# Two-layer hybrid decoder: six weight slots, a third sample state, narrow pooling on GpSimd, and an even recurrence

## The edit

- The ring of weights has six slots instead of seven (8 KB a partition each).
- The recurrence of a tile starts every six projection groups (before: at 0, 5, 10, 16 of 24).
- The gate products `tmp4` have two pairs of buffers, taken in turn by tile; VectorE waits for GpSimd's use two tiles back instead of one.
- The bfloat16 sample states `Sinb` have three buffers instead of two, and are cast two steps ahead instead of one.
- The pooling groups with windows 2 and 4 run on GpSimd with buffers of their own; VectorE keeps the windows 8 and 16. All four groups are placed beside the `vv` steps.
- Layer 0's `vS` and first three `v` steps are placed between the transposes of the first five tiles; the transposes of the woven tiles come one step later.
- `vtkS` moves to another address, so its wait names a later sample store.

```diff
-NSLOT = 7
+NSLOT = 6
...
-            n = base + (5 * j if last else (0, 5, 10, 16)[j])
+            n = base + (5 * j if last else 6 * j)
...
         for i in range(1, 4):
-            slots.put(n + 4 + i, ("T", "i", 0, t + i - 1), ("hx", "i", 0, t + i))
-        slots.put(n + 8, ("T", "i", 0, t + 3))
+            if i > 1:
+                slots.put(n + 4 + i, ("T", "i", 0, t + i - 2))
+            slots.put(n + 4 + i, ("hx", "i", 0, t + i))
+        slots.put(n + 8, ("T", "i", 0, t + 2))
+        slots.put(n + 9, ("T", "i", 0, t + 3))
...
-            out += [("vv", l, b, g)] + ([("pl", l, b, 3 - g // 2)] if g % 2 == 0 else [])
+            out += [("vv", l, b, g)] + ([("pl", l, b, 3 - g // 2), ("pl", l, b, 1 - g // 2)] if g % 2 == 0 else [])
...
-            out += [("u", l, b, g)] + ([("pl", l, b, 1 - g // 2)] if g % 2 == 0 else [])
+            out += [("u", l, b, g)]
...
+    early = [("vS", 0, 0)] + [("v", 0, 0, 0, j) for j in range(3)]
     for t in range(5):
         out += [("norm", "i", 0, t + 2)] if t < 3 else []
         out += [("hx", "i", 0, t + 1)] if t < 4 else []
         out += [("T", "i", 0, t)]
+        if t == 0:
+            out.append(("layer", 0))
+        if 1 <= t < 4:
+            out.append(early[t - 1])
     for l in range(DEPTH):
-        out.append(("layer", l))
-        first = gla_main(l, 0)
+        if l:
+            out.append(("layer", l))
+        first = [st for st in gla_main(l, 0) if st not in early[:3]]
...
-    tmp4 = [sba("tmp4_%d" % i, [128, 4, 128], F32, 69 + 2 * i) for i in range(2)]
+    tmp4 = [[sba("tmp4_%d%d" % (p, i), [128, 4, 128], F32, (69, 101)[p] + 2 * i) for i in range(2)] for p in range(2)]
...
-    Sinb = [sba("Sinb%d" % i, [128, 2, 256], BF16, 96 + i) for i in range(2)]
+    Sinb = [sba("Sinb%d" % i, [128, 2, 256], BF16, (96, 97, 105)[i]) for i in range(3)]
...
+                if t >= 2:
+                    dve.wait_ge(*at("H4m", l, t - 2, h2))
                 if t:
-                    dve.wait_ge(*at("H4m", l, t - 1, h2))
                     dve.wait_ge(*full(("N", l, t - 1, h2)))
...
+        def narrow_pool(l, b, g):
+
+            src, dst = xf[:, g, :], OBC[b % 2][:, g, :]
...
+            G.tensor_tensor(out=pq[0][:, 1:527], in0=src[:, 1:527], in1=src[:, 0:526], op=ALU.add).then_inc(*sig("narrow", l, b, g, 0))
+            pool.wait_ge(*at("narrow", l, b, g, 0))
+            cur = pq[0]
+            if g:
+                cur = pq[1]
+                G.tensor_tensor(out=cur[:, 3:527], in0=pq[0][:, 3:527], in1=pq[0][:, 1:525], op=ALU.add).then_inc(*sig("narrow", l, b, g, 1))
...
+            G.tensor_scalar(out=cur[:, 15 + n0:15 + T], in0=cur[:, 15 + n0:15 + T], scalar1=1.0 / WINDOWS[g], scalar2=None, op0=ALU.mult).then_inc(*sig("narrow", l, b, g, 4))
+            pool.wait_ge(*at("narrow", l, b, g, 4))
+            G.tensor_tensor(out=dst[:, n0:T], in0=cur[:, 15 + n0:15 + T], in1=src[:, 15 + n0:15 + T], op=ALU.subtract).then_inc(*sig("narrow", l, b, g, "end"))
...
                 pool.wait_ge(*at("Sfld0", l, 0))
-                G.tensor_copy(out=Sinb[0][:, :, :], in_=Sf[0][:, :, :]).then_inc(*sig("Sinb", l, 0))
+                for u in range(2):
+                    pool.wait_ge(*at("Sfld%d" % u, l, u))
+                    G.tensor_copy(out=Sinb[u][:, :, :], in_=Sf[u][:, :, :]).then_inc(*sig("Sinb", l, u))
             elif kind == "smp":
                 _, l, u = st
-                n = u + 1
+                n = u + 2
                 if n < 2 * NSEQ_S:
-                    if n >= 2:
-                        pool.wait_ge(*full(("kvS", l, n - 2)))
+                    if n >= 3:
+                        pool.wait_ge(*full(("kvS", l, n - 3)))
                     pool.wait_ge(*at("Sfld%d" % (n % NSF), l, n))
-                    G.tensor_copy(out=Sinb[n % 2][:, :, :], in_=Sf[n % NSF][:, :, :]).then_inc(*sig("Sinb", l, n))
+                    G.tensor_copy(out=Sinb[n % 3][:, :, :], in_=Sf[n % NSF][:, :, :]).then_inc(*sig("Sinb", l, n))
             for c in after.get(st, ()):
                 pool.wait_ge(*full(last_key[c]))
                 load(c + NSLOT)
```

More of the change, by code:

```diff
@@ L176, in timetable @@
             input_norms(slots)
-            first = weave(first, slots) + slots.pop(GLA_SLOTS)
+            first = weave(first, slots)
+            for n in sorted(slots):
+                first += slots[n]
         else:
@@ L382, in build @@
     fix = sbc("fix", [128, 16])
+    fixq = sbc("fixq", [128, 16])
     eblP = [sbc("eblP%d" % h, [128, 17]) for h in range(4)]
@@ L393, in build @@
     END = nc.sbuf_usable_end // 32 * 32
-    assert W + 101 * KB <= END, (W + 101 * KB, END)
+    assert W + 109 * KB <= END, (W + 109 * KB, END)
     def sba(name, shape, dt, kb):
@@ L450, in build @@
     pt = [nc.alloc_sbuf_tensor_at("pt%d" % i, [128, 528], F32, offset=W + 24 * KB + 8448 + 2112 * i) for i in range(2)]
+    pq = [sba("pq%d" % i, [128, 528], F32, (106, 86)[i]) for i in range(2)]
     OBC = [sba("OBC%d" % i, [128, KT, T], BF16, (37, 0)[i]) for i in range(2)]
@@ L455, in build @@
     xptok = sba("xptok", [128, 512], F32, 59)
-    vtkS = sba("vtkS", [128, 512], BF16, 88)
+    vtkS = sba("vtkS", [128, 512], BF16, 93)
     xpo = sba("xpo", [128, 512], F32, 89)
@@ L721, in pe_program @@
                         c = (2 * q + hf) * 128 + i * LS
-                        z = mm(o[:, c:c + LS], Sinb[u % 2][:, q, hf * 128:(hf + 1) * 128], kqS[:, 0, h, i * LS:(i + 1) * LS],
+                        z = mm(o[:, c:c + LS], Sinb[u % 3][:, q, hf * 128:(hf + 1) * 128], kqS[:, 0, h, i * LS:(i + 1) * LS],
                                start=False, stop=i == NSEQ_S - 1, skip_group_check=True)
@@ L1091, in act_program @@
                 else:
-                    act.wait_ge(*at("pool", l, b - 1, 0, "end"))
+                    act.wait_ge(*at("pool", l, b - 1, 2, "end"))
+                    act.wait_ge(*at("narrow", l, b - 1, 0, "end"))
                     act.wait_ge(*at("phist", l, b - 1))
@@ L1127, in act_program @@
                 act.wait_ge(*freed(st))
-                act.wait_ge(*at("gst%d" % (29 % NSF), l, 29))
+                act.wait_ge(*at("gst%d" % (31 % NSF), l, 31))
                 A(out=vtkS[:, :], in_=sgvo[:, :], func=AF.Copy).then_inc(*sig("vtkS", l))
@@ L1150, in act_program @@
                         act.wait_ge(*at("gst%d" % (u % NSF), l, u))
+                    act.wait_ge(*at("narrow", l, NB - 1, 0, "end"))
                 act.wait_ge(*full(st))
@@ L1376, in dve_program @@
                     dve.wait_ge(*at("hst6", 0))
-                gated(("o", l, t, h2), l, t, h2, go[b % 2][:, 4 * h2:4 * h2 + 4, t % 4 * 128:(t % 4 + 1) * 128], tmp4[h2][:, :, :], sqg[h2])
+                gated(("o", l, t, h2), l, t, h2, go[b % 2][:, 4 * h2:4 * h2 + 4, t % 4 * 128:(t % 4 + 1) * 128], tmp4[t % 2][h2][:, :, :], sqg[h2])
             elif kind == "sp1":
@@ L1449, in dve_program @@
                 if b:
-                    dve.wait_ge(*at("pool", l, b - 1, 0, "end"))
+                    dve.wait_ge(*at("pool", l, b - 1, 2, "end"))
+                    dve.wait_ge(*at("narrow", l, b - 1, 0, "end"))
                 V.tensor_copy(out=xf[:, :, 0:15], in_=phist[:, :, :]).then_inc(*sig("xpre", l, b))
@@ L1457, in dve_program @@
                 V.tensor_copy(out=phist[:, :, :], in_=xf[:, :, T:T + 15]).then_inc(*sig("phist", l, b))
-            elif kind == "pl":
+            elif kind == "pl" and st[3] >= 2:
                 _, l, b, g = st
@@ L1517, in dve_program @@
                     finals[m4] = last
+                    dve.wait_ge(*at("narrow", l, NB - 1, 0, "end"))
                     if hf == 0 and kind == "br" and st[3] == 1:
@@ L1592, in pool_program @@
         G = nc.gpsimd
+        pools = []
+        def narrow_pool(l, b, g):
+            src, dst = xf[:, g, :], OBC[b % 2][:, g, :]
+            if pools:
+                pool.wait_ge(*at(*pools[-1]))
+            pools.append(("narrow", l, b, g, "end"))
+            pool.wait_ge(*at("xpre", l, b))
+            pool.wait_ge(*freed(("xp", l, b, g)))
+            G.tensor_tensor(out=pq[0][:, 1:527], in0=src[:, 1:527], in1=src[:, 0:526], op=ALU.add).then_inc(*sig("narrow", l, b, g, 0))
[4 more added lines that the diff above has]
+                G.tensor_tensor(out=cur[:, 3:527], in0=pq[0][:, 3:527], in1=pq[0][:, 1:525], op=ALU.add).then_inc(*sig("narrow", l, b, g, 1))
+                pool.wait_ge(*at("narrow", l, b, g, 1))
+            n0 = 0
+            if b == 0:
+                n0 = 16
+                pool.wait_ge(*at("invc", 0))
+                G.tensor_tensor(out=fixq[:, :], in0=cur[:, 15:31], in1=invc[:, g, :], op=ALU.mult).then_inc(*sig("narrow", l, b, g, 2))
+                pool.wait_ge(*at("narrow", l, b, g, 2))
+                G.tensor_tensor(out=dst[:, 0:16], in0=fixq[:, :], in1=src[:, 15:31], op=ALU.subtract).then_inc(*sig("narrow", l, b, g, 3))
```

(20 more changed lines are left out.)

## The program it belongs to

```python
hn = rms_norm(h, norm_mix)
q, k, v, g_out, g_lr, xp, u, vv, gates = jnp.split(hn @ w_in, offs, axis=-1)
# A: gated linear attention, 4 heads, d_k 128, d_v 256, state carried along the tokens
g_log = jax.nn.log_sigmoid(g_lr @ w_gk2 + b_gk) / 16.0
o, s_new = gla_mix(q, k, v, g_log, s_gla, gla_chunk)      # S_t = diag(a_t) S_{t-1} + k_t^T v_t
branch_a = (rms_norm(o, gla_norm) * jax.nn.silu(g_out)) @ w_br_a
# B: trailing means over 2, 4, 8, 16 tokens, one window for each 128 channels, minus the token
pool_out, new_hist = pool_mix(xp, pool_hist, n_prev, w_pool_mix, pool_scale)
branch_b = pool_out @ w_br_b
# C: spatial gate in chunks of 128 tokens
branch_c = spatial_gate(jax.nn.gelu(u), jax.nn.gelu(vv), w_spatial, b_spatial) @ w_br_c
ga, gb, gc = jnp.split(jax.nn.sigmoid(gates), 3, axis=-1)
h = h + (ga * branch_a + gb * branch_b + gc * branch_c) @ w_out
a = jax.nn.relu(rms_norm(h, norm_ffn) @ w_ff1)
h = h + (a * a) @ w_ff2
```

## The kernel as it stood

| what | before |
|---|---|
| time, median of 3 runs | 2479.74 us (2477.52 to 2883.86) |
| the profiled execution | 2483.43 us, span of its slowest core 2482.4 us |
| spans of the 8 cores | 2461.5 to 2482.4 us |
| TensorE busy | 2373.5 us, 96% of the span |
| VectorE busy | 1254.5 us, 51% |
| ScalarE busy | 842.3 us, 34% |
| GpSimd busy | 213.3 us, 9% |

### Profiler output for the unedited kernel

How to read it: one execution, slowest core, us unless ns; L and a number is a source line. 1 busy time by engine, 2 the same in 40 slices (tenths; PEclk the granted TensorE clock), 3 DMA queues, 4 the chain that set the end, 5 groups by cost and what they waited for, 6 DMA issues and landing times.

```text
span 2482.4 us, 39180 instructions; the slowest of 8 cores (2461.5 to 2482.4 us)
## 1 busy us (share of the span) xinstructions
PE 2373.5 (96%) x13466; PEld 1173.7 (47%) x13466; DVE 1254.5 (51%) x2084; ACT 842.3 (34%) x1598; POOL 213.3 (9%) x234
## 2 busy tenths in 40 slices
PE   6899889999999999999999988999999999999998
PEld 3444444545445444444454444445454454444444
DVE  3566675334357333443655656643433654333446
ACT  4565564222223111111345655531222331111133
POOL 1032320000000000000011232100000000000000
PEclk9999999999999999999999999999999999999999
DMA  9533926227174040413361366251623722222102
GB/s 189 107 98 103 173 64 150 98 71 150 68 161 78 1 68 1 68 18 60 92 138 43 107 136 132 98 133 69 124 63 115 149 43 35 34 35 34 18 35 111
DMA packets 140394, 215.42 MB, mean 87 GB/s; under 512 B 11403, under 2 KB 121483, under 8 KB 134026
## 3 DMA queue, kind: packets, MB, share of 16 engines
q0 software_dynamic: 82112, 78.46, 22.5%
q1 hardware_dynamic: 58090, 134.45, 15.7%
HBM read 237.80 MB, written 54.00 MB: 118 GB/s over the span
## 4 chain that ended last, share of the span: by engine, by line
PE 84%; DVE 6%; DMA 4%; issue 3%; ACT 3%; SPq 0%; DVEq 0%; POOL 0%; ACTq 0%; POOLq 0%
PE ps L553 41%; PE ps L567 27%; PE ps L818 9%; PE ps L561 3%; DMA Sf<-sgla 2%; DVE pt L1222 2%; PE ps L593 1%; DVE tmp L1238 1%; DMA vec_t<-vecs 1%; PE ps L838 1%; DVE Sf L1413 1%; DMA xt<-xp 1%; DMA gla_s<-Sf 1%; DVE U L1363 0%; ACT lv L958 0%
## 5 line engine op out<-in xcount | busy, mean ns | idle before, releaser
L553 PE MATMUL ps<-hnP,wring 128*128 128x512 bf16 x5120 | 1174.1, 381 | 9.7 <-DVE Sf L1413 3.1
L553 PEld LDWEIGHTS ps<-hnP,wring 128*128 128x128 bf16 x5120 | 500.3, 98 | 592.7 <-issue 23.7
L567 PE MATMUL ps<-wring,a 128*128 128x512 bf16 x2048 | 448.9, 379 | 0.0
L1169 ACT ACTIVATE rl<-ps 128x512 f32<-128x512 f32 x272 | 162.4, 597 | 648.3 <-PE ps L553 547.8
L1556 DVE TENSOR_TENSOR a<-rl 128x512 bf16<-128x512 f32 x256 | 177.2, 692 | 280.0 <-ACT rl L1169 280.0
L567 PEld LDWEIGHTS ps<-wring,a 128*128 128x128 bf16 x2048 | 199.7, 98 | 237.4
L1574 DVE TENSOR_TENSOR h<-h,ps 128x512 f32<-128x512 f32 x272 | 186.7, 687 | 224.8 <-PE ps L567 224.8
L1154 ACT ACTIVATE sg<-ps 128x512 f32<-128x512 f32 x192 | 114.7, 597 | 406.1 <-PE ps L553 406.1
L567 PE MATMUL ps<-wring,hnP 128*128 128x512 bf16 x768 | 188.3, 395 | 15.8 <-DVE U L1363 9.5
L1525 DVE TENSOR_TENSOR tmp<-sg,ps 128x512 f32<-128x512 f32 x136 | 93.5, 687 | 167.2 <-PE ps L818 154.4
L1523 DVE TENSOR_TENSOR acc<-sg,ps 128x512 f32<-128x512 f32 x68 | 46.7, 687 | 174.6 <-PE ps L818 160.9
(11 more groups left out here) (214 smaller groups left out, 2056.7 us busy)
## 6 DMA issues: line engine op xcount, KB each, us to landing
wring<-w_ff POOLq DMA_DIRECT2D x32, 1024.0 KB, 11.7
wring<-w_in POOLq DMA_DIRECT2D x30, 1024.0 KB, 14.2
Sf<-sgla SPq DMA_DIRECT2D x64, 256.0 KB, 3.1
gla_s<-Sf SPq DMA_DIRECT2D x64, 256.0 KB, 2.4
H4s<-H_d SPq DMA_DIRECT2D x16, 1024.0 KB, 4.9
OBs<-OB_d SPq DMA_DIRECT2D x16, 1024.0 KB, 7.6
h_d<-h SPq DMA_DIRECT2D x17, 512.0 KB, 2.6
h<-h_d SPq DMA_DIRECT2D x17, 512.0 KB, 9.2
```

What stands on the lines that cost most here:

```text
L553: i = mm(o[:, 0:n], w[:, kt, c0:c0 + 128], hn(b)[:, kt, :], start=kt == 0, stop=kt == KT - 1)
L567: i = mm(o, rows_[:, kt, :], w[:, kt, :], start=kt == 0, stop=kt == kts - 1)
L1169: A(out=rl[n % 4][:, :], in_=bank(st), func=AF.Relu).then_inc(*free(st))
```

## Forecast, written ahead of the run

The prediction took TensorE to bound the kernel, busy for 2373.50 of 2482.00 us. Its terms, 10 + 11 + 4 + 5 - 3 = 27 us, led from 2479.7 to about 2453 us, with a range of 2428 to 2476 us.

## On the chip

Change in run time: +0.55%.

The changed kernel took 2492.49 us (median of five runs, four of them between 2491.20 and 2492.70), against 2477.52 and 2479.74 us of the kernel before. The ratio is 1.0055, with a 95% interval of 1.0030 to 1.0079: slower by half a per cent. On this chip an execution at times has one half of its cores at a lower clock and takes far longer, with either kernel; those are left out of every comparison here.

What follows compares the result with a forecast made beforehand.

Steps and rivals of the forecast that it cites:

- the likeliest class of the forecast: Whole kernel: a time within 2% of the kernel before, given a chance of 0.84.
- Pooling moved off VectorE: Mixing stage: two pooling groups on GpSimd win nothing directly; GpSimd gains some 10 us of work, which fits a block.
- The even spacing and the second pair of gate products: Recurrence: these save about 4 us of TensorE's 7.2 us wait for the masked attention.
- The early projections: Input transposes: these fill perhaps 10 us of TensorE's 23.9 us wait for normalized rows.
- The third sample state: Sample products: a third buffer, cast two ahead, takes 11 us of TensorE's 15.7 us wait for the bfloat16 state.
- Six slots: Weight ring: 3 us taken off the gain for weights that come late.
- the strongest case for a slowdown: Four branch-half starts each wait 14.2 us for a late weight matrix: 57 us lost against 27 won, 2510 us.
- Fewer gaps: TensorE's clock: fewer gaps give back some 5 us of lost clock.

## Looking back

### Why the prediction was wrong

The main cause of the slowdown is the narrow pooling (the groups with windows 2 and 4) on GpSimd. It lengthens the VectorE instructions that run beside it, VectorE frees PSUM banks later, and TensorE waits: the mixing stretch of a layer, from its first pooling copy to its first branch product, grew by about 8 us (118.5 to 126.8 and 119.2 to 126.8 us, medians of the eight cores). The changed kernel took 0.55% more than the one before. With the pooling alone put back on VectorE the stretches took 118.5 and 118.1 us and the kernel 0.13% less than before; with that part and six slots alone in the old kernel it took 0.64% more; and with GpSimd's pooling cut to 16 of 512 tokens, everything else in place, 0.37% less than before.

Point by point, against a forecast of 2453 us and a measurement of 2492.5 (that the time stayed within 2% of the one before, the likeliest class of the forecast, came about on the other side of it):

- **Pooling moved off VectorE "should win nothing directly", because mixing hides vector work, and GpSimd's operations of "some 10 us" fit into a block. This step failed.** GpSimd's price was right: its seven operations of a later block sum to 1.16 + 1.20 + 1.65 + 1.39 and 1.16 + 1.65 + 1.39 us, 9.6 us. That relieving VectorE wins little was right too: with the pooling cut short the stretches took 117.2 us, 1.3 and 2.0 less than before. But the vector work was not all hidden: in the kernel before, TensorE already waited in each mixing stretch 4.8 us for a state update (`U`) and 1.1 us for the last sample eviction (`OBS`), both by VectorE. And the price on VectorE was put at nothing. A 128x524 add of two SBUF operands takes 0.70 us on VectorE with GpSimd at rest and 1.29 us on average, up to 2.00, beside a GpSimd TENSOR_TENSOR. So VectorE reached the last sample eviction 3 us later with one group less to do, TensorE's wait there grew from 1.11 to 3.96 us, and the clock then fell to 1.2 GHz for a while. Two more waits in the stretch grew with it, for `U` from 4.8 to 6.4 us a layer and for a masked attention of 2.5 us that had been hidden. The page "SBUF — State Buffer" of the Trainium skill, section "Who interferes with whom", says that a "DVE instruction with two SBUF inputs contends with a GpSimd instruction that reads SBUF", and not with one that only writes it. The traces agree for the two-input TENSOR_TENSOR, 0.70 against 1.29 us, and for a memset, which only writes, 0.69 us with it and without. Beside a TENSOR_SCALAR, which also reads SBUF, they show less: 0.99 us on average for an add of 0.70 us, and nothing for one of 0.43 us.
- **The even spacing and the second pair of gate products were to "save about 4 us" of waiting for the masked attention. The spacing cost instead.** With the pooling alone put back that wait was 5.2 us on the slowest core, against 7.2 before, so some of the saving was there. But with the old spacing put back the changed kernel went from 1.0055 to 1.0018 of the kernel before, and the attention stretches, which lie ahead of the mixing ones, were 4.7 and 2.5 us shorter. The even slots put a head norm among the copies of the output gate (`go`), which need another ScalarE table: 53 table loads a core instead of 41, and a wait of TensorE for `go` of 9.2 us that the kernel before did not have. The forecast looked at TensorE's gaps alone and not at the order it made on ScalarE.
- **The early projections were to fill "perhaps 10 us" of the start.** The mechanism was right: the start, up to the first low-rank gate product of block 1, is 7.2 us shorter, and waits for normalized rows fell from 23.9 to 13.9 us. Part was paid back, since the first projections, now ahead of their weights, wait 6.8 and 3.1 us for them. (The diff places `vS` and the first two `v` steps early; the list of changes says three.)
- **The third sample state "should take 11 us". This term was mis-sized.** TensorE's wait for the states fell from 15.7 to 8.0 us between the slowest cores, but 15.7 us was the largest of eight: before, the cores waited 2.4 to 15.7 us, with a median of 7.4; after, 1.5 to 10.6, with a median of 4.6. With pooling and spacing put back the median was 4.9 us, and attention in layers 0 and 1 was only 1.8 and 0.3 us shorter than before. So the part won some 3 us on a typical core, not 11. In the changed kernel 205.3 of the 270.3 us that GpSimd idles before 60 of these 64 casts end with a state's load, so another cast buffer would probably not remove most of the wait; no run tested that. The wait matters for the slowest core all the same: with pooling and spacing put back, the four cores that waited 7.8 to 12.0 us for states had spans of 2466.4 to 2471.4 us, and the four that waited 1.4 to 2.0 us had 2452.0 to 2455.4 us.
- **Six slots were to cost 3 us, and in the strongest case for a slowdown 57 us, by weights that come late at the four starts of a branch half.** Neither came. With six slots and GpSimd pooling alone in the old kernel, TensorE waited for weights once on eight cores, for 0.9 us. Beyond the first 60 us no core of the changed kernel waited for a weight load, and the long stretches behind mixing changed by under 1 us each. That case named the right side with the wrong mechanism.
- **Fewer gaps were to give back 5 us of clock.** None came: the slowest core's mean clock went from 0.988 to 0.986. There were not fewer gaps but longer ones in the mixing stretch; around its end, from 420 to 440 us, the granted clock fell from 1.00 to 0.83.

One thing stays open: the attention stretch of layer 0, which the pooling does not touch, was 197.1 us in the changed kernel and 200.4 us with the pooling put back, so single stretches there are sure only to some 3 us, and the cost of the even spacing to about as much. The waits for the sample states, which differ from core to core, may make part of this.

### What to carry to other kernels

Before work is moved to GpSimd to relieve VectorE, price it on both engines: look up VectorE's mean length in stretches where GpSimd is busy, not only GpSimd's own. Here VectorE had time to spare on average, and the move still cost 16 us, because at three places of each mixing stage TensorE waited for VectorE's next result. When a schedule is spread more evenly for one engine, check what it does to the order on the others; here the even spacing put a table reload between two evictions and cost more than it won.

### What the runs showed of the hardware

- VectorE instructions with two SBUF operands are held while a GpSimd TENSOR_TENSOR runs, and small ones by far more than their own length: a 128x256 addition of 0.41 us took up to 1.49 us. Beside a GpSimd TENSOR_SCALAR of 1.44 to 1.78 us the hold was short: 128x520 adds of 0.70 us with nothing else beside them took at most 1.10 us.
- On GpSimd the multiplication by a constant was slower than an addition of two tensors, 1649 ns on average for 128x512 against 1161 ns for 128x526, and never under 1488 ns. By VectorE's fused form the product and the subtraction together took 0.69 us.
- A wait costs more than its length where the clock falls behind it: after the 3.96 us for the last sample eviction the next matmul group ran at 1.2 GHz and took 3.57 us, where the kernel before, which waited 1.11 us there, ran it at 2.4 GHz in 1.89 us.
